# High and low single-pass score products for the 64-wide heads, two maps on the two halves of the rows

## The edit

Turned queries and keys of the two 64-wide branches are kept as two rounded tensors, `q_high` with a low part and `k_high` with a low part. ScalarE writes the high part and VectorE the low part of each turned piece. A score is then the sum of three single-pass products, and two of them run for the two row halves in turn: the two maps of a differential head, or two neighbouring sliding-window heads, whose two banks are taken together. The low parts lie where `x` and `acc` (and parts of `y` and `k`) lie: `acc` is saved to memory and loaded back in the first layer, `x` is loaded again, and the loads of the mask and gains of a later layer are moved behind the last scores of the second layer. The dense branch stays as it was.

```diff
--- before.py
+++ after.py
@@ -392,6 +392,15 @@
         top[0] += 5 * K16
         QT = place("q_turned", [P, 8, 512], at=R)
         KTT = place("k_turned", [P, 8, 512], at=R + K16)
+        QH = place("q_high", [P, 8, 512], F32R, at=R)
+        KH = place("k_high", [P, 8, 512], F32R, at=R + K16)
+        QL_ACC = place("q_low_by_acc", [P, 8, 512], F32R, at=R + 4 * K16)
+        QL_X = place("q_low_by_x", [P, 8, 512], F32R, at=X_AT)
+        QL_LAT = place("q_low_lat", [P, 8, 256], F32R, at=X_AT)
+        KL_X = place("k_low_by_x", [P, 8, 512], F32R, at=X_AT)
+        KL_Y = place("k_low_by_y", [P, 4, 512], F32R, at=R + 3 * K16)
+        KL_ACC = place("k_low_by_acc", [P, 4, 512], F32R, at=R + 4 * K16)
+        KL_K = place("k_low_by_k", [P, 4, 512], F32R, at=R + K16 + K16 // 2)
         V = place("v", [P, 4, D], at=R + 2 * K16)
         Y = place("y", [P, 4, D], at=R + 3 * K16)
         ACC = place("acc", [P, 4, D], at=R + 4 * K16)
@@ -472,6 +481,20 @@
         def ps(key):
             return banks[S.bank(key)[0]]
 
+        def q_low(l, r, h, n, t):
+
+            if l:
+                return QL_LAT[:, h:h + n, P * (t - 2):P * (t - 2) + P]
+            return (QL_ACC if r == 1 else QL_X)[:, h:h + n, P * t:P * t + P]
+
+        def k_low(l, r, h, n, cols):
+
+            if r == 2:
+                return KL_K[:, h:h + n, cols]
+            if l == 0:
+                return KL_X[:, h:h + n, cols]
+            return KL_Y[:, h:h + n, cols] if h < 4 else KL_ACC[:, h - 4:h - 4 + n, cols]
+
 
         staged = [(s[1], t) for s in steps if s[0] == "gemm" and s[1].kind in
                   ("mla_q", "mla_kv", "rope", "swa_k", "b_qk") for t in s[1].tiles]
@@ -538,7 +561,18 @@
 
         def by_vector(u, n):
 
-            return u.kind in ("b_qk", "mla_kv") or (n % 2 == 1 and u.kind in ("rope", "mla_q"))
+            return u.kind in ("b_qk", "mla_kv") or (n % 2 == 1 and u.kind == "mla_q")
+
+        def parted(u, t):
+
+            l, cols = u.key[1], slice(P * t, P * t + P)
+            if u.kind == "swa_k":
+                return KH[:, 0:4, cols], k_low(l, 2, 0, 4, cols), None
+            j = u.more["j"]
+            if u.more["name"] == "dk":
+                return KH[:, 4 * j:4 * j + 4, cols], k_low(l, 1, 4 * j, 4, cols), None
+            r = 1 if u.more["name"] == "dq" else 2
+            return QH[:, 4 * j:4 * j + 4, cols], q_low(l, r, 4 * j, 4, t), SCALE[r]
 
         def chunk_src(c):
             (src, k, kt, col, width) = chunks[c]
@@ -546,6 +580,8 @@
             for i in src[1:]:
                 w = w[i]
             return w[P * k:P * (k + kt), col:col + width].rearrange("(k p) n -> p k n", p=P)
+
+        acc_spill = nc.dram_tensor("acc_spill", [P, 4 * D], F32, kind="Internal").ap()
 
         block = ctx.enter_context(nc.Block())
 
@@ -612,7 +648,22 @@
                 load(CSB[:, n, :, :], dram["k_rope_b"][n].rearrange("(t p) f -> p t f", p=P), "tables_landed")
             load(SMASK[:, :, :], dram["k_swa_mask"].rearrange("t p f -> p t f"), "tables_landed")
 
-            pool.wait_ge(*S.at("normed", (1, 1, 1)))
+            for t in ALL_TILES:
+                for j in range(2):
+                    pool.wait_ge(*S.emptied((("t", 0, 0, j), t)))
+            load(acc_spill, ACC[:, :, :].rearrange("p t d -> p (t d)"), "acc_saved")
+            for m in range(2):
+                pool.wait_ge(*S.filled(("s", 0, 1, ALL_TILES[-1], DH - 1, m)))
+            pool.wait_ge(S.sem("acc_saved"), 16)
+            load(ACC[:, :, :].rearrange("p t d -> p (t d)"), acc_spill, "acc_back")
+            for h in (SH - 2, SH - 1):
+                pool.wait_ge(*S.filled(("s", 0, 2, ALL_TILES[-1], h, 0)))
+            for t in ALL_TILES:
+                x = dram["ctx"] if t in CTX_TILES else dram["x"]
+                load(X[:, t, :], x[0, P * (t % 2):P * (t % 2) + P, :], f"x{t}_back")
+
+            for h in (SH - 2, SH - 1):
+                pool.wait_ge(*S.filled(("s", 1, 2, LAT_TILES[-1], h, 0)))
             load(BMASK[:, :, :], dram["k_b_mask"].rearrange("g p f -> p g f"), "b_mask_landed")
             for n, name in enumerate(("b_q_gain_2", "b_k_gain_2")):
                 for g in range(NBG):
@@ -797,17 +848,27 @@
                         t, h = todo[i]
                         nk = P * len(key_tiles(t))
                         qk_ready(l, r, t, h)
-                        for m in range(MAPS[r]):
-
-                            b = take("turn4" if i < FIRST else "wide", ("s", l, r, t, h, m))
-                            if r == 0:
-                                q, k = QT[0:MQ, h, P * t:P * t + P], KTT[0:MQ, h, 0:nk]
-                            elif r == 1:
-                                q, k = QT[64 * m:64 * m + 64, h, P * t:P * t + P], KTT[64 * m:64 * m + 64, h, 0:nk]
-                            else:
-                                o = 64 * (h % 2)
-                                q, k = QT[o:o + 64, h // 2, P * t:P * t + P], KTT[o:o + 64, h // 4, 0:nk]
-                            pe.matmul(banks[b][:, 0:nk], q, k, start=True, stop=True).then_inc(*fills(b))
+                        if r == 0:
+                            b = take("turn4" if i < FIRST else "wide", ("s", l, r, t, h, 0))
+                            pe.matmul(banks[b][:, 0:nk], QT[0:MQ, h, P * t:P * t + P], KTT[0:MQ, h, 0:nk],
+                                      start=True, stop=True).then_inc(*fills(b))
+                        elif r == 1 or h % 2 == 0:
+                            halves = [(h, 0), (h, 1)] if r == 1 else [(h, 0), (h + 1, 0)]
+                            two = [take("turn4" if i < FIRST else "wide", ("s", l, r, t, hh, m)) for hh, m in halves]
+                            hq, hk = (h, h) if r == 1 else (h // 2, h // 4)
+                            q_high, k_high = QH[:, hq, P * t:P * t + P], KH[:, hk, 0:nk]
+                            ql = q_low(l, r, hq, 1, t).rearrange("p a c -> p (a c)")
+                            kl = k_low(l, r, hk, 1, slice(0, nk)).rearrange("p a c -> p (a c)")
+                            for m, b in enumerate(two):
+                                a = slice(64 * m, 64 * m + 64)
+                                pe.matmul(banks[b][:, 0:nk], q_high[a], k_high[a], start=True, stop=False)
+                            for m, b in enumerate(two):
+                                a = slice(64 * m, 64 * m + 64)
+                                pe.matmul(banks[b][:, 0:nk], ql[a], k_high[a], start=False, stop=False)
+                            for m, b in enumerate(two):
+                                a = slice(64 * m, 64 * m + 64)
+                                pe.matmul(banks[b][:, 0:nk], q_high[a], kl[a], start=False,
+                                          stop=True).then_inc(*fills(b))
                     if LAG <= i < len(todo) + LAG:
                         t, h = todo[i - LAG]
                         pe.wait_ge(*S.at("probs", (l, r, t, h)))
@@ -1262,16 +1323,10 @@
                     cols = slice(P * t, P * t + P)
                     if u.kind == "mla_q":
                         j = u.more["j"]
-                        ins = nc.scalar.mul(QT[0:MQ, 4 * j:4 * j + 4, cols], src, SCALE[0])
-                    elif u.kind == "swa_k":
-                        ins = nc.scalar.copy(KTT[:, 0:4, cols], src)
-                    else:
-                        j = u.more["j"]
-                        if u.more["name"] == "dk":
-                            ins = nc.scalar.copy(KTT[:, 4 * j:4 * j + 4, cols], src)
-                        else:
-                            ins = nc.scalar.mul(QT[:, 4 * j:4 * j + 4, cols], src, SCALE[1])
-                    ins.then_inc(*S.empties(key))
+                        nc.scalar.mul(QT[0:MQ, 4 * j:4 * j + 4, cols], src, SCALE[0]).then_inc(*S.empties(key))
+                        continue
+                    hi, _, scale = parted(u, t)
+                    nc.scalar.activation(hi, src, ACT.Copy, scale=scale or 1.0).then_inc(*S.up("turned_high", key))
 
             def attend_first(l, r, qt):
                 load_table(ACT.Exp)
@@ -1550,6 +1605,8 @@
                         else:
                             v.tensor_tensor(RT[:, :], src[:, :], G[:, t, cols], ALU.mult).then_inc(*S.empties(key))
                             dve.wait_ge(*S.emptied(key))
+                            if l == 0 and r == 1:
+                                dve.wait_ge(S.sem("acc_back"), 16)
                             link(v.tensor_tensor(ACC[:, t, cols], ACC[:, t, cols], RT[:, :], ALU.add))
                             S.same("acc_summed", (l, r, t, j), "vector_step")
                     elif kind == "update":
@@ -1557,6 +1614,8 @@
                         s = 0 if t in CTX_TILES else 1
                         dve.wait_ge(*S.filled(key))
                         dve.wait_ge(*S.emptied(("gate", l, s, j)))
+                        if l == 0:
+                            dve.wait_ge(S.sem(f"x{t}_back"), 16)
```

(22 more changed lines are left out.)

## The program it belongs to

```python
# differential: 8 heads, two maps of width 64 per head
s = jnp.einsum('bqhmd,bkhmd->bhmqk', q * (DIFF_HD ** -0.5), k)
p = jax.nn.softmax(s.astype(jnp.float32), axis=-1)
a = (p[:, :, 0] - lam * p[:, :, 1]).astype(v.dtype)
return jnp.einsum('bhqk,bkhd->bqhd', a, v)
...
# sliding window: 16 heads of width 64 on 4 key heads; all context keys, local keys masked to 128
s_loc = jnp.where(mask, jnp.einsum('bqhgd,bkhd->bhgqk', qg, kb).astype(jnp.float32), NEG_INF)
s_ctx = jnp.einsum('bqhgd,bkhd->bhgqk', qg, k_ctx)
p_ctx, p_loc = sink_softmax(sink, (s_ctx, s_loc))
```

## The kernel as it stood

| what | value |
|---|---|
| time, median of 3 | 2581.24 us (2578.19 to 2582.22) |
| span of the profiled execution | 2578.0 us |
| TensorE busy, products | 2502.6 us (97%) |
| VectorE busy | 1491.7 us (58%) |
| ScalarE busy | 1238.1 us (48%) |
| chain that ended last, TensorE's share | 87% |
| score products (L810), busy | 185.8 us, x480 |
| high and low weight products of the chain (L706, L707, L708) | 24%, 23%, 23% of the span |
| VectorE's maxima (L1823), busy | 139.4 us, x240 |
| granted TensorE clock | full from the second fortieth of the span on |

### Profiler output for the unedited kernel

The page is one execution under the profiler, slowest core; times in us unless marked ns, Lnnn a source line. Parts: engine busy times, 40 slices in busy tenths (PEclk is TensorE's granted clock), DMA queues, the critical chain, the costliest instruction groups (busy, mean ns, idle before and its releaser), DMA issues.

```text
span 2578.0 us, 32806 instructions
## 1 busy us (share of the span) xinstructions
PE 2502.6 (97%) x12517; PEld 2015.6 (78%) x12517; DVE 1491.7 (58%) x2454; ACT 1238.1 (48%) x2303; POOL 20.2 (1%) x37
## 2 busy tenths in 40 slices
PE   5999999999999999899999999999999998999999
PEld 2978788677886787788886886878888887888887
DVE  5563333774446444665637666565669946556565
ACT  5652322654245333475426544455456645554643
POOL 1000000000000000000000000000000000000000
PEclk8999999999999999999999999999999999999999
DMA  7412323113320033352531440456555561555554
GB/s 219 125 58 82 115 90 98 42 42 114 90 74 9 17 98 106 98 168 84 178 98 42 140 147 9 147 167 194 163 176 183 172 204 58 182 174 182 179 170 138
DMA packets 163807, 311.54 MB, mean 121 GB/s; under 512 B 10218, under 2 KB 22420, under 8 KB 163396
## 3 DMA queue, kind: packets, MB, share of 16 engines
q1 hardware_dynamic: 161812, 303.75, 37.2%
q0 software_dynamic: 1840, 5.69, 0.9%
HBM read 308.35 MB, written 1.05 MB: 120 GB/s over the span
## 4 chain that ended last, share of the span: by engine, by line
PE 87%; DVE 7%; ACT 3%; issue 2%; DMA 1%; SPq 1%; ACTq 0%; DVEq 0%
PE bank L706 24%; PE bank L708 23%; PE bank L707 23%; PE bank L725 6%; PE bank L810 5%; PE bank L829 4%; DVE neg_max L1823 2%; DVE w_low_part L1453 1%; ACT w_high_part L1006 1%; DMA w_raw<-in_w_mod_dram 1%; PE bank L882 1%; PE bank L936 0%; SPq L558 0%; DVE map_ratio L1836 0%; DVE a_v L1944 0%
## 5 line engine op out<-in xcount | busy, mean ns | idle before, releaser
L1453 DVE TENSOR_TENSOR w_low_part<-w_raw,w_high_part 128x1024 fp32r<-128x1024 f32 (+3 forms) x592 | 695.3, 1190 | 767.4 <-ACT w_high_part L1006 765.8
L1006 ACT ACTIVATE w_high_part<-w_raw 128x1024 fp32r<-128x1024 f32 (+3 forms) x592 | 605.3, 1033 | 883.8 <-PE bank L708 866.9
L706 PE MATMUL bank<-w_high_part,h_high 128*128 128x512 f32 (+3 forms) x2128 | 811.4, 381 | 2.6 <-DVE h_low L1732 1.2
L708 PE MATMUL bank<-w_high_part,h_low 128*128 128x512 f32 (+3 forms) x2128 | 806.6, 379 | 0.0
L707 PE MATMUL bank<-w_low_part,h_high 128*128 128x512 f32 (+3 forms) x2128 | 806.4, 379 | 0.0
L706 PEld LDWEIGHTS bank<-w_high_part,h_high 128*128 128x128 f32 x2128 | 400.4, 188 | 79.6 <-issue 5.1
L708 PEld LDWEIGHTS bank<-w_high_part,h_low 128*128 128x128 f32 x2128 | 400.4, 188 | 74.2
L707 PEld LDWEIGHTS bank<-w_low_part,h_high 128*128 128x128 f32 x2128 | 400.6, 188 | 72.3
L1295 ACT ACTIVATE stage<-bank,neg_max 128x512 f32<-128x512 f32 (+1 forms) x240 | 147.1, 615 | 156.6 <-DVE neg_max L1826 95.5
L725 PEld LDWEIGHTS bank<-ident,stage 128*128 128x128 f32 (+1 forms) x1112 | 124.9, 140 | 115.2 <-issue 98.5
L810 PE MATMUL bank<-k_turned,q_turned 64*128 64x512 f32 (+3 forms) x480 | 185.8, 560 | 2.5 <-ACT stage L1295 1.7
(11 more groups left out here) (246 smaller groups left out, 2194.9 us busy)
## 6 DMA issues: line engine op xcount, KB each, us to landing
w_raw<-in_w_in_dram SPq DMA_DIRECT2D x160, 512.0 KB, 3.4
w_raw<-in_a_w_in_dram SPq DMA_DIRECT2D x96, 512.0 KB, 4.2
w_raw<-in_b_w_in_dram SPq DMA_DIRECT2D x80, 512.0 KB, 4.5
w_raw<-in_w_mod_dram SPq DMA_DIRECT2D x48, 512.0 KB, 3.9
w_raw<-in_w_branch_dram SPq DMA_DIRECT2D x48, 512.0 KB, 4.5
w_raw<-in_a_w_out_dram SPq DMA_DIRECT2D x32, 512.0 KB, 4.6
w_raw<-in_c_w_in_dram SPq DMA_DIRECT2D x32, 512.0 KB, 3.5
w_raw<-in_w_out_dram SPq DMA_DIRECT2D x16, 512.0 KB, 3.9
```

The lines of the kernel that those rows point to most:

```text
L706: pe.matmul(o, high, wh, start=(k == 0), stop=False)
L708: mm = pe.matmul(o, low, wh, start=False, stop=(k == u.kt - 1))
L1006: nc.scalar.activation(WH[:, c % PART_SLOTS, 0:kt, 0:width], RAW[:, c % RAW_SLOTS, 0:kt, 0:width], ACT.Copy).then_inc(*S.up("w_high", c))
L1453: v.tensor_tensor(WL[:, s, 0:kt, 0:width], RAW[:, r, 0:kt, 0:width], WH[:, s, 0:kt, 0:width].bitcast(F32), ALU.subtract).then_inc(*S.up("w ...
```

## On the chip

The edit saved 1.0% of the run time.

The changed kernel takes 2554.6 us (median of 4 runs, 2553.0 to 2555.2) against 2581.5 us: a ratio of 0.990, 95% interval 0.9886 to 0.9914, or 27 us less.

What follows compares the result with a forecast made beforehand. TensorE was taken to bound the kernel where the change acts. Gains of 35, 6, 10 and 2 us made 53 us; less 5 us charged for the split, 2533 us was predicted, 8 in 10 between 2508 and 2561.

Steps and rivals of the forecast that it cites:

- sliding-window term: Sliding-window branch: overlapped products cut TensorE's work per head to 1.9 us; 35 us over 512 keys, 6 us over 256.
- the way to end slower that the prediction named: Halves do not overlap in single-pass form: six products cost 1.4 us a pair, gain about 15 us, 2590 us; slower 0.07.
- the differential branch was given 12 us: Differential branch, where VectorE soon bounds: perhaps 10 us for 32 heads over 512 keys, 2 us for the short ones.
- the split was charged 5 us: Turned queries and keys: ScalarE's high and VectorE's low parts, made under projections that TensorE bounds, charged 5 us.
- The copies of `acc` and `x`: Copies of `acc` and `x` out and back: they ride beside the weights.

## Looking back

### Why the prediction held, and which of its steps did not

The prediction was 2533 us with a range of 2508 to 2561 us; 2554.6 us lies inside, near its slow end, and the direction was right. The gain of 27 us is little more than half of the 48 us that it summed up, and two of its terms were wrong, each by about 12 us and both to the same side. The width of the range held that, not the sum: 48 us, less 12 and 12, and 3 more in the sliding-window loops, is the 27 us measured.

**The main cause of the gain is that two sliding-window heads run side by side on the two halves of the rows, not that their products are single-pass.** With float32 products paired that way, and nothing split, the kernel took 2535.8 us. With single-pass products in that branch alone, but one head at a time, it took 2581.4 us, as the kernel before; in its profiled execution 13.6 us at TensorE's lower clock hid a gain of 6 to 7 us (an estimate), which is still a small part. Paired, the scores of two heads take 0.91 us in single-pass form and 1.06 us in float32; alone, one head takes 0.89 and 1.06 us. So the split saves 0.15 to 0.17 us on a pair or on a lone head, and the pairing makes two heads cost what one did. In the two sliding-window loops the pairing in float32 brought 42.4 us. The split on top of it brought 2.1 us in layer two and nothing in layer one, where 3.4 us of the loop ran at the lower clock, and it cost 4.6 us where these queries and keys are turned; with both in the sliding-window branch alone the kernel took 2541.0 us, with the pairing alone 2535.8 us.

**The sliding-window term was right within 3 us.** The prediction read that TensorE had no idle time there at 2.54 us a head, that overlap would bring TensorE's work to 1.9 us, and counted 41 us. A head over 512 keys now takes 1.86 us, and the two loops are 44.2 us shorter. Heads over 256 keys gained about 0.4 us each (two in 2.04 us, where one took 1.44 us) and not the 0.2 us that was counted. That halves overlap had to be taken from the float32 products of the differential branch, and it carried over to single-pass ones; the way to end slower that the prediction named, that they would not overlap, did not come.

**Failed step: the differential branch was given 12 us and brought 0.2 us.** The prediction said that VectorE "soon bounds" there. It bounded already: busy 28.95 of 30 us before and 28.97 after, in loops of 70.4 and 70.3 us. The two maps of a head also overlapped already, so that only 1.06 against 0.91 us was at stake. With VectorE's maximum cut to 128 keys in both kernels, the changed form came out ahead by just 2.2 and 2.1 us in the two loops. The prediction had the row on that overlap before it, and still counted 0.3 us a head, twice what was at stake.

**Failed step: the split was charged 5 us and cost 17.3 us.** The 17.3 us are the growth of the four stretches in which queries and keys are turned. The prediction held that this work hides under projections that TensorE bounds. On average it does, but the work comes in a burst at the seam between two projections: rotation takes about 2.1 us of VectorE per tile, a low part adds 0.69 us, and four banks must be emptied before the next projection can go through its tiles. TensorE then waits for a bank, or for the last low part before the first scores. With the low parts moved behind the bank reads the kernel took 2550.6 us, and the four stretches together stayed as long (17.8 us above the kernel before). The waits for banks, 7.3 us, were gone, but the first scores waited 12.8 us for low parts in place of 7.5 us, and about 5 us more (an estimate) went to stretches at the lower clock that followed such waits. So the order of the work is a part of this cost and its amount the larger one. With the differential branch put back to float32 the kernel took 2541.0 us, 13.6 us less than with the whole change, and the two stretches ahead of the differential loops went back to their old length (280.1 and 185.1 us). The copies of `acc` and `x` cost nothing that shows, as forecast: no wait ends with one, and the saved `acc` was under way at 336.9 us and landed 7.7 us later, long before the first low part overwrote it at 380.7 us.

**What stays open.** 1.6 us were lost in the dense loop of layer two, where the granted clock read 0.51 for 3.4 us. As much was won behind the sliding-window loop of layer two, where the kernel before had 3.4 us at 0.50 and the changed one reads 1.00 over the same products. So both are the clock, and they cancel. In two of the other kernels, which have no lower clock in that dense loop, it takes 39.3 us as before. Why the clock falls where it does is not shown. How far ScalarE's high parts, which the low parts wait for, add to the burst was not tried. Nor was a kernel with low parts late ahead of the differential loops and early ahead of the sliding-window ones, where each order was the better one (5.6 and 6.1 us).

The Trainium skill, "FP8 and Floating Point Precision", section "TensorE Precision Notes", says that true float32 takes four passes through the array. The trace is near that: a head's 1.06 us less the 0.2 us around it is 0.86 us, where four single-pass steps of 0.23 us would be 0.92 us. By that count three single-pass products in place of four passes are worth a quarter, about 0.2 us; 0.15 to 0.17 us were measured. The Trainium skill, "TensorEngine Tiling (Array Packing)", section "Key Properties", says that a change of the tiling mode drains TensorE. The trace is in line with it, though no run here tells a drain from other causes: next to products on all rows, the first single-pass step of a head is followed after 0.34 us and the last after 0.32 us, where the step between takes 0.23 us. Pairing pays these 0.2 us once for two heads.

### What to carry to other kernels

When a change combines a cheaper form with a better placement, price each alone first: here placement alone, an edit of a few lines, gave 44 us (2579.6 to 2535.8 us), and the cheaper form alone none (2581.4 us), or some 6 us had its clock stayed full. Where contractions use half the rows, look whether neighbours on the other half stand next to each other in TensorE's order; with a transpose and a product on all rows between them, each paid in full here (1.06 us a head, against 1.06 us for two). Work that is added to an engine with idle time is free only if it does not stand in a burst ahead of something that releases a bank.

### What the runs showed of the hardware that was not expected

TensorE ran products of the two row halves side by side even where the program had three of one half ahead of three of the other: the second half's first product started 0.01 us after the first's, ahead of two products that stand before it in the program, and the pair took 0.91 us in both orders. Here products kept the order in which the kernel writes them only within a half; whether TensorE itself changes it, or a step before it, the trace does not tell.

In a wait of 5.3 us TensorE's clock fell to its lower level, 1.2 GHz, and it stayed there for the first 4.9 us of work after the wait. The busy times of the kernel that makes the low parts late, within these 4.9 us and then later, show it (granted clock 0.50 and 1.00):

```profile
755.80:759.60 3.80, 3.80 (x19) 3.78 (x18) 1.86 (x6) 1.90 (x7) 0.00 (x0) 0.50 0.02 4
759.80:765.00 5.20, 5.20 (x46) 5.20 (x45) 1.48 (x2) 2.12 (x2) 0.00 (x0) 1.00 0.49 119
```

Products over 256 columns followed each other every 0.21 us in the first and every 0.12 us in the second, so that this wait cost about 1.6 us more than its own length. Shorter waits in that kernel, with TensorE busy for 1.2 to 2.0 of some 4 us, were followed by 3.3 us at the lower clock too, while in the changed kernel the same places read full.
